# Another place within 512 bytes for the operand tiles of the MLPs and of the pointwise convolution

### What does this kernel compute?

```python
D_FF = 4 * D_MODEL
...
def _conformer_conv(a_val, a_gt, w_dw, b_dw, ln_g, ln_b, w_pw, b_pw):
    ...
    y = jax.nn.silu(_layernorm(y, ln_g, ln_b))
    return y @ w_pw + b_pw
...
def sqrelu_mlp(h, w1, w2):
    a = jax.nn.relu(h @ w1)
    return (a * a) @ w2
...
        x = x + sqrelu_mlp(rmsnorm(x, norm_mlp[i]), mlp_w1[i], mlp_w2[i])
```

### Which lines change?

Pads are put ahead of the operand tiles, and one pad is taken away. The pads are in float32 elements per partition, 4 bytes each; the tiles that follow in the same allocation move with them. Nothing else is changed: no instruction, shape, order, wait or transfer. Counted in bytes per partition from RAW, modulo 512, the places are:

| tile | before | after |
|---|---|---|
| WH, WL (weights) | 0, 0 | 0, 0 |
| A1h, A1l | 448, 448 | 448, 448 |
| A2h, A2l | 0, 0 | 0, 0 |
| PWh, PWl | 448, 448 | 192, 256 |
| Bh, Bl of the first MLP, buffer 0 | 0, 0 | 64, 128 |
| Bh, Bl of the first MLP, buffer 1 | 0, 0 | 192, 256 |
| A3h, A3l | 448, 448 | 128, 320 |
| Bh, Bl of the second MLP, buffer 0 | 0, 0 | 320, 384 |
| Bh, Bl of the second MLP, buffer 1 | 0, 0 | 480, 32 |

```diff
@@ -133,7 +133,9 @@
     KTe = sb("KT", [128, 8, 256], ctx=ctxq)
     Ve = sb("V", [128, 2, 1024], ctx=ctxq)
     ctxq.close()
+    sb("pad_pwh", [128, 64], ctx=ctx)
     PWh = sb("PWh", [128, 8, 256], F32R, ctx)
+    sb("pad_pwl", [128, 16], ctx=ctx)
     PWl = sb("PWl", [128, 8, 256], F32R, ctx)
     ctx.close()
     SCF = SC[:, :, :].rearrange("p a b -> p (a b)")
@@ -239,10 +241,17 @@
     SPR = nc.dram_tensor("s5_r", (16, 128, 2, 4, 160), F32, kind="Internal").ap()
 
     def mlp_memory(i, ctx):
-        B = [(sb(f"Bh{i}0", [128, 8, 256], F32R, ctx), sb(f"Bl{i}0", [128, 8, 256], F32R, ctx))]
+        pads = ((16, 16, 16, 16), (0, 16, 24, 16))[i]
+
+        def operand(n, p):
+            if p:
+                sb(f"pad_{n}", [128, p], ctx=ctx)
+            return sb(n, [128, 8, 256], F32R, ctx)
+
+        B = [(operand(f"Bh{i}0", pads[0]), operand(f"Bl{i}0", pads[1]))]
         RE = [sb(f"RE{i}{j}", [128, 512], ctx=ctx) for j in range(2)]
         SQ = [sb(f"SQ{i}{j}", [128, 512], ctx=ctx) for j in range(2)]
-        B.append((sb(f"Bh{i}1", [128, 8, 256], F32R, ctx), sb(f"Bl{i}1", [128, 8, 256], F32R, ctx)))
+        B.append((operand(f"Bh{i}1", pads[2]), operand(f"Bl{i}1", pads[3])))
         return [b[0] for b in B], [b[1] for b in B], RE, SQ
 
     ctx = ExitStack()
@@ -259,12 +268,13 @@
     ctxs.close()
 
     ctx = ExitStack()
+    sb("pad_a3h", [128, 48], ctx=ctx)
     A3h = sb("A3h", [128, 16, 256], F32R, ctx)
+    sb("pad_a3l", [128, 48], ctx=ctx)
     A3l = sb("A3l", [128, 16, 256], F32R, ctx)
     VL = [sb(f"VL{i}", [128, 512], ctx=ctx) for i in range(2)]
     SGt = [sb(f"SGt{i}", [128, 512], ctx=ctx) for i in range(2)]
     GR2 = sb("GR2", [128, D], ctx=ctx)
-    sb("pad_b", [128, 16], ctx=ctx)
     MLP.append(mlp_memory(1, ctx))
     ctx.close()
```

### What does the profiler show before the change?

One profiled execution on the slowest core, in us unless ns is written; L12 is line 12 of the kernel. 1 busy time (PEld: TensorE's weight loads), 2 busy tenths in 40 slices (PEclk: granted clock), 3 DMA queues, 4 the chain that ended last, 5 costly groups with the idle time before them and its releaser, 6 DMA issues.

```text
span 2881.1 us, 46128 instructions
## 1 busy us (share of the span) xinstructions
PE 2841.2 (99%) x19454; PEld 2585.9 (90%) x19454; DVE 1848.5 (64%) x2543; ACT 1408.0 (49%) x1980; POOL 374.1 (13%) x420
## 2 busy tenths in 40 slices
PE   8999999999999999999999999989999999999998
PEld 8999988998899998999998899878889899988997
DVE  6998655776576665677665666677555555555555
ACT  5434645556555555444444445654545444444444
POOL 0000000000000000007883654122000000000000
PEclk9999999999999999999999999999999999999999
DMA  7555455552555555567776666586655555555553
GB/s 243 191 190 174 137 201 182 190 188 88 175 188 171 171 174 176 191 203 241 237 239 214 237 234 210 200 248 194 199 191 190 194 197 194 190 190 196 197 192 132
DMA packets 288047, 557.99 MB, mean 194 GB/s; under 512 B 25376, under 2 KB 35872, under 8 KB 287584
## 3 DMA queue, kind: packets, MB, share of 16 engines
q1 hardware_dynamic: 275328, 514.49, 54.3%
q0 software_dynamic: 5600, 22.78, 2.0%
q10 hardware_dynamic: 6912, 17.76, 1.8%
HBM read 530.87 MB, written 24.12 MB: 193 GB/s over the span
## 4 chain that ended last, share of the span: by engine, by line
PE 91%; DVE 4%; ACT 2%; DMA 1%; issue 1%; SPq 0%; ACTq 0%; POOL 0%; DVEq 0%
PE G L506 86%; PE T L506 3%; DVE WL L1714 1%; ACT WH L1103 1%; DVE Y L1722 1%; DMA FD<-s_k 1%; PE T L585 1%; DMA s_k<-VAR 1%; DVE XX L1714 0%; PE G L983 0%; ACT L1100 0%; ACT SC_e L1106 0%; DVE ZZ L2374 0%; DVE ST L1795 0%; DVE SC_e L1722 0%
## 5 line engine op out<-in xcount | busy, mean ns | idle before, releaser
L1714 DVE TENSOR_TENSOR WL<-RAW,WH 128x1024 fp32r<-128x1024 f32 (+1 forms) x948 | 1183.1, 1256 | 766.3 <-ACT WH L1103 756.6
L1103 ACT ACTIVATE WH<-RAW 128x1024 fp32r<-128x1024 f32 (+1 forms) x948 | 994.7, 1056 | 1027.7 <-PE G L506 1026.5
L506 PE MATMUL G<-A1h,WH 128*128 128x256 f32 (+1 forms) x2587 | 720.4, 280 | 3.1 <-DVE WL L1714 2.1
L506 PE MATMUL G<-A1l,WH 128*128 128x256 f32 x2560 | 712.9, 278 | 0.0
L506 PE MATMUL G<-A1h,WL 128*128 128x256 f32 x2560 | 711.5, 278 | 0.0
L506 PEld LDWEIGHTS G<-A1h,WH 128*128 128x128 f32 x2587 | 487.3, 189 | 7.0 <-DVE WL L1714 3.1
L506 PEld LDWEIGHTS G<-A1l,WH 128*128 128x128 f32 x2560 | 483.9, 189 | 0.4
L506 PEld LDWEIGHTS G<-A1h,WL 128*128 128x128 f32 x2560 | 482.9, 189 | 0.0
L506 PE MATMUL G<-WH,Bh 128*128 128x512 f32 x1024 | 399.3, 390 | 0.6 <-DVE WL L1714 0.6
L506 PE MATMUL G<-WH,Bl 128*128 128x512 f32 x1024 | 398.5, 389 | 0.0
L506 PE MATMUL G<-WL,Bh 128*128 128x512 f32 x1024 | 398.5, 389 | 0.0
(11 more groups left out here) (332 smaller groups left out, 3461.5 us busy)
## 6 DMA issues: line engine op xcount, KB each, us to landing
RAW<-in_mlp_w SPq DMA_DIRECT2D x256, 1024.0 KB, 5.3
RAW<-in_even_w_in SPq DMA_DIRECT2D x52, 1024.0 KB, 5.1
RAW<-in_a_w_in SPq DMA_DIRECT2D x48, 1024.0 KB, 5.2
RAW<-in_b_w_glu SPq DMA_DIRECT2D x32, 1024.0 KB, 5.2
RAW<-in_odd_w_in SPq DMA_DIRECT2D x20, 1024.0 KB, 5.1
RAW<-in_even_w_out SPq DMA_DIRECT2D x16, 1024.0 KB, 5.0
RAW<-in_odd_w_out SPq DMA_DIRECT2D x16, 1024.0 KB, 5.0
RAW<-in_a_w_out SPq DMA_DIRECT2D x16, 1024.0 KB, 5.0
```

Source lines behind the costliest of these rows:

```text
L506: return e.matmul(out, lhsT, rhs, start=start, stop=stop, skip_group_check=True)
L1103: return e.activation(out, in_, ACT.Copy, scale=scale, bias=0.0)
L1714: return e.tensor_tensor(out, a, b, op)
```

### What were the times without the change?

| | before |
|---|---|
| time, median of 2 (lowest to highest) | 2876.56 us (2874.26 to 2878.85) |
| span of the profiled execution | 2881.1 us |
| PE busy | 2841.2 us, 99% |
| PEld (weight load) busy | 2585.9 us, 90% |
| DVE, ACT, POOL busy | 64%, 49%, 13% |
| mean granted TensorE clock | 0.995 |
| second MLP, first to last matmul | 2173.1 to 2872 us of the span |
| matmuls of 128x512 with Bh or Bl stationary, both MLPs | 3 x 1024 |
| matmuls of 128x256 with A3h or A3l moving, second MLP | 3 x 1024 |

### What was expected?

TensorE was taken to bound the kernel through the distance between its matmuls. To 2876.6 us it added 3 us for moving B and nothing for A3 and PW, giving 2880 us, range 2850 to 2895 us.

### Faster or slower?

New time over old: 1.0113, so slower.

The kernel takes 2908.12 us (2907.37 to 2908.88) against 2876.56 us: slower, ratio 1.0113, 95% interval 1.0084 to 1.0142, so 31.6 us more. The span of the profiled execution is 2907.1 us (2881.1 before).

The account below looks back on a forecast made before the run.

Parts of the forecast that it names:

- TensorE sets the end: Whole kernel: the chain that ended last is 91% PE, so TensorE's work decides the finishing time.
- only the distance between its matmuls can move the time: Second MLP: TensorE is busy 698.62 of 699 us at granted clock 1.00, so only matmul spacing can change its time.
- a change within 2%: Whole kernel: measured time within 2% of the time before, given chance 0.87; slower had 0.05.
- a dearer stationary operand: Down products, both MLPs: moving B off 0 costs up to 2.2 ns per matmul, 7 us; half counted, 3 us.
- no cost for the moving operand: A3 and PW: moving tiles at 448 and at 0 both cost 0.443 ns per column, so moving them changes nothing.
- The rival for the other side: Both MLPs: other places win back a sixteenth lost to weight load meeting moving read, 82 us, 2795 us; chance 0.08.
- Its argument against: MLP and GLU matmuls: the equal rate of three operand pairings speaks against other places winning back the sixteenth.

### Why was the prediction wrong?

**The cause.** The kernel became 31.6 us slower because the distance between matmuls in the MLPs grew while TensorE worked without a gap at a granted clock of 1.00, and that distance depends on where the operand tile lies relative to the rest of the layout. Down products (B stationary, 512 weight columns moving) went from 226.7 ns to between 229.0 and 231.2 ns each, up products of the second MLP from 113.3 ns to between 117.0 and 118.9 ns (means over a part of a product, from the starts of its matmuls). With the B tiles alone moved the kernel took 2896.45 us, with the A3 and PW tiles alone 2888.65 us, against 2877.40 us; the two surpluses add up to 30 us. With all tiles, the weights' too, moved by 64 bytes together it took 2877.11 us, no different, and with B alone by 64 bytes 2901.58 us. With B alone at 256 it took 2874.50 us: moving tiles costs nothing by itself.

**What held.** The forecast was 2880 us, at most 2895. It said that TensorE sets the end and that only the distance between its matmuls can move the time. The second MLP after the change is 19.9 us longer with TensorE as busy as before, and the splits on VectorE and ScalarE are unchanged to 1 ns. The direction, slower, held too, and so did the outcome that it held most likely, a change within 2%. Its reason for slower, a dearer stationary operand, was real, but is 11.7 of the 31.1 us that the parts add up to.

**The step that failed: no cost for the moving operand.** The forecast compared a moving activation tile at 448 with moving weights at 0, found 0.443 ns per column for both, and expected nothing from moving A3 and PW. But one was in a product with 256 columns and the other in one with 512, with different stationary tiles: two pairings that both happened to be good say nothing of a third. The trace of before held a slower pairing of the same form. In the sparse attention's projections A2h and A2l, at 0, are the moving operand of 256 columns over weights at 0. Timeline of the kernel before there, 45 steps:

```profile
528.04 0.28 PE L506 MATMUL G<-A2h_o,WL 128*128 128x256 f32 x1
...
533.44 0.28 PE L506 MATMUL G<-A2h_o,WL 128*128 128x256 f32 x1
```

5.40 us, 120.0 ns each, 6% more than the 113.3 ns of A3 at 448, in the same form of product. A2 was moved in no run, so that its own 6.7 ns are due to the place is not shown; PW was moved, and at 256 it took 119.9 ns against 113.3 at 448. With A3 and PW alone at their new places the kernel took 11 us more (A3 11.1 us, PW 1.1 us by the trace). That is the term that was put at zero. In the changed kernel it is 13.2 + 1.1 = 14.3 us, some 2 of which come only with the B tiles moved as well (see the third term).

**A term too small: the stationary operand.** The forecast took 2.2 ns from A1 at 448 as the most that moving B could cost, 7 us, and counted half. B put at 448 does take 229.0 ns. But cost depends on the place: 226.7 ns at 0 and 256, 229.0 at 448, 232.4 at 128, 233.3 at 64. The places of the change gave 4.9 + 6.8 = 11.7 us over both MLPs. A single sampled place was no bound, and it wasn't even the worst of the trace before: in the first projections of V the same A1 at 448 is stationary under 512 columns, and takes 233.3 ns there (lines in the last section). With that 6.6 ns the most for 3072 matmuls is 20 us and not 7.

**A term that was missing: a slower rhythm that lasts.** Up products have two steady distances for the same operands at the same places, 113.3 and 117.8 ns. Once in one, they mostly keep it for a whole part of 384 matmuls. After the change, the first MLP's parts behind B at 64 and 128 ran at 117.8 ns and those behind B at 192 and 256 at 113.3 ns, 5.1 us in all, with their own operands untouched. With only B moved, parts of the second MLP did the same, although A3 was back at 448. Before the change all up parts behind down products ran at 113.3 ns. What precedes doesn't settle it alone: with all B at 64 four parts of the first MLP and part of a fifth ran at 117.8 ns, and none of the second. In the changed kernel A3 pays for its place and for this together: 13.2 us, against 11.1 us with A3 and PW alone moved.

The sum of the parts, from the starts of the matmuls: B 11.7, A3 13.2, A1 behind B 5.1, PW 1.1, together 31.1 us; measured 31.6. The forecast had 3 us for all of it, and its range room for 18.

**The rival for the other side.** 226.7 and 113.3 ns are 544 and 272 periods of 2.4 GHz, a sixteenth more than there are columns. The forecast gave a small chance to other places winning this back, 82 us. No place tried was faster than 226.7 and 113.3 ns. Its argument against, that three pairings run at one rate, didn't hold in its own rows: two took 0.443 ns per column, A1 at 448 in the GLU 0.447.

**Contention with other engines isn't needed for it.** In the last stretch of the changed kernel the DMA engines are idle; windows (PE, PEld, DVE, ACT, POOL busy and counts, clock, DMA share, GB/s), and the timeline of 36 steps in it:

```profile
2880.00:2890.00 10.00, 10.00 (x45) 8.09 (x45) 7.93 (x10) 4.42 (x7) 0.00 (x0) 1.00 0.01 2
```

```profile
2881.20 0.40 PE L516 MATMUL G<-WH,Bh 128*128 128x512 f32 x1
...
2889.52 0.40 PE L516 MATMUL G<-WH,Bh 128*128 128x512 f32 x1
```

DMA share 0.01, and still 8.32 us, 231.1 ns. Sorted by what the other engines did in that moment, the second MLP's B steps with VectorE, ScalarE and GpSimd all idle take 231.6 ns (120 of them) after the change and 226.6 (64 of them) before. The Trainium skill says in SBUF — State Buffer, section "SBUF: two separate sides", that TensorE's accesses never wait for another engine's; these figures agree. In the same page, section "A bandwidth-pool intuition that's wrong (but worth ruling out)", weight loads have a second, independent read port. By that alone one would expect no effect of the place of one operand relative to another, and here there is one: B at 64 with weights at 0 took 233.3 ns, with both moved 226.7. The measurement decides.

The Trainium skill's TensorE: Matmul & The Clock Gate, section "Back-to-back issue gap", says that spacing is set by the weight load and the matmul together. It gives about 216 ns for an isolated gap of 512 columns and about 131 ns for a sustained stream. These traces, in float32r, show 226.7 at best and 233.3 at worst, by place; the measurement decides.

**What stays open.** What meets in SBUF or in TensorE wasn't separated: the shift moved all tiles together, so "relative to the weight tiles" is the reading that fits every run, but the weights were never moved alone, and 64 bytes is the only common shift tried. What starts and ends the slower rhythm isn't known either, nor how much of a place's cost is such a rhythm: 233.3 ns is what B takes at 64 and also what A1 at 448 takes in some executions.

### What carries over to other kernels?

When TensorE is busy without a gap, take the distance between the starts of two matmuls for every form of product and every operand tile, and compare equal forms: 120.0 against 113.3 ns in one trace is a hint that a place in SBUF costs time. Look at each tile in more than one product and execution, since the same tile at the same place can show two distances. Treat the places of stationary and moving tiles as one setting, to be measured per form of product; here stationary tiles of a product with 512 moving columns were best at a distance of 0 or 256 bytes from the weights, and moving tiles of 256 columns at 448. A pad added anywhere above shifts everything that follows it, so check these distances after any change of the layout.

### What did the runs show of the hardware that was not expected?

- The distance between back-to-back float32r matmuls depends on the operands' places relative to each other, by up to 6.6 ns of 226.7 (512 columns, B at 64) and 6.6 of 113.3 (256 columns, PW at 256), at a granted clock of 1.00. A common shift of 64 bytes changes nothing.
- A stream of matmuls can settle at one of two distances, 113.3 or 117.8 ns, with the same operands, and stay there for hundreds of matmuls. The pointwise convolution with PW at 448 ran at 113.3 ns in three traces (before, with the change's B places alone, with everything shifted) and at 117.8 ns in the two that moved B alone to 256 or to 64, although B is used only later.
- Products of 512 columns do this too. In the first projections, where the change moved no operand, A1 at 448 is stationary for V: 36 steps took 8.40 us in the trace before (233.3 ns) and 8.24 us in the one after (228.9 ns):

```profile
151.10 0.40 PE L506 MATMUL G<-WH,A1l 128*128 128x512 f32 x1
...
159.50 0.40 PE L506 MATMUL G<-WH,A1l 128*128 128x512 f32 x1
```

```profile
150.98 0.39 PE L516 MATMUL G<-WH,A1h 128*128 128x512 f32 x1
...
159.22 0.39 PE L516 MATMUL G<-WH,A1h 128*128 128x512 f32 x1
```

- Three of the eight traces show 233.3 ns there and five 228.9. The up products beside them go with it, here in 45 steps of 5.30 us before and 5.10 us after:

```profile
179.96 0.28 PE L506 MATMUL G<-A1l,WH 128*128 128x256 f32 x1
...
185.26 0.28 PE L506 MATMUL G<-A1l,WH 128*128 128x256 f32 x1
```

```profile
179.96 0.28 PE L516 MATMUL G<-A1l,WH 128*128 128x256 f32 x1
...
185.06 0.28 PE L516 MATMUL G<-A1l,WH 128*128 128x256 f32 x1
```

- Parts that nobody touched differ between profiled executions. The first MLP's first up matmul starts at 1173.4 us in the trace before and at 1167.6 us after; 4.8 us of this arise in the first projections, with this rhythm. The stretch between the MLPs took from 286.2 us (with B alone at 256, mean granted clock 0.99) to 295.9 us (the changed kernel, 0.96) over the eight traces. Both fit the spread of the kernel before from 2872 to 2887 us; parts of a trace are compared more sharply than totals.
